# The last gate tile in two halves of 256 tokens, in two accumulator banks

## The chip, the cores and the metric

The kernel runs on one core of a Trainium2 chip. A core has TensorE (PE, the matrix engine), VectorE (DVE), ScalarE (ACT) and GpSimd (POOL), which each work through their own instructions in order and wait for one another by semaphores; SyncE (SP) issues most of the transfers. The metric is the time of the whole program on the device, in microseconds (us), as the median of several runs; lower is better.

## The reference

One decoder layer on 512 tokens of 2048 features, in float32. Nearly all of it (input projection, RWKV-7 mixing and attention, output projection, MLP) lies ahead of the stage that is changed. What the change touches is the last stage, the gated embedding and the final norm:

```python
    gate = jax.nn.sigmoid(rmsnorm(h, norm_ple[i]) @ w_ple_gate[i])
    h = h + gate * (p[i] @ w_ple_proj[i])
return rmsnorm(h, norm_final)
```

Here h is 512 x 2048, w_ple_gate 2048 x 2048, p 512 x 256 and w_ple_proj 256 x 2048.

## The kernel before

Activations are held with features on the 128 partitions and the 512 tokens along the row: h is 16 tiles of 128 features x 512 tokens. A matmul in float32 is made of three float32r products: each operand x is split into x_hi (rounded, by ScalarE) and x_lo = x - x_hi (by VectorE), and hi*hi, lo*hi and hi*lo are summed in one PSUM bank.

**The gate stage** makes 16 tiles (numbered 0 to 15 here). For each one, `gemm` (L567) does 16 x 3 matmuls of 128 x 512 into acc[tile % 2]. The weights of a tile come in two units of 8 slices, in slots 0 and 1 of w_raw. Each slot has one buffer: the next tile's unit is rounded by ScalarE (`hi_unit`, L1147) only when the matmuls of this tile that use the slot are done, then VectorE writes w_lo (`lo_unit`, L1581) and signals w_split. gemm waits for w_split slot by slot, so it can start on slot 0 while slot 1 is made. Behind each tile `embed` (L1079) does six matmuls of the embedding product into bank[tile % 2]; it waits for ple_split, the signal that VectorE has made the low part of that tile's slice of w_ple_proj (`ple_unit`, L2073).

**Element-wise work of a tile** (`gated`, on both engines): VectorE ev = acc * rstd (L2078); ScalarE gt = sigmoid(ev) (L1520); VectorE gt = gt * bank (L2083) and h = h + gt (L2085); ScalarE sq = h^2 (L1162) and h = h * norm_final (L1523). GpSimd sums sq over the tiles, save for tile 15.

**The order at the end** is written out by hand. On ScalarE and VectorE: tile 15's w_hi and w_lo units, `gated` of tile 14, then `ple_units`/`ple_unit` of tile 15 (pw_hi, pw_lo), then `gated` of tile 15. On TensorE: gemm of tile 15, embed of tile 15, then `turn_tokens` (L1092, 16 units of four transposes of h, L1107) for units 0 to 4, `sum_tokens` (L1113) over sumsq and over tile 15's sq, and units 5 to 15. Units 3 and 5 reuse acc[0] and acc[1], units 4 and 6 bank[0] and bank[1]. When the sums are there, VectorE and ScalarE make the inverse root (L2105, L1548 with a load of ScalarE's function table, L2107), then scale the transposed units into ot, and SyncE stores the 16 units.

Of the kernel before, what the change touches and what calls it, by code (L numbers as in the profile page):

```python
# [32 lines left out]
ALU = mybir.AluOpType  # L33
ACT = mybir.ActivationFunctionType
# [4 lines left out]
T = 512  # L39
KT = D // P  # L40
# [64 lines left out]
def build(nc, x, p, norm_mix, w_in, mu_shift, w0, w2, a0, a2, g2, k_k, k_a, r_k, gn_w, gn_b, b_f, q_norm,  # L105
# [38 lines left out]
    ev = sb("ev", [P, 2, T], top)
# [13 lines left out]
    acc = [nc.alloc_psum_tensor(f"acc{i}", [P, T], F32) for i in range(2)]  # L158
    bank = [nc.alloc_psum_tensor(f"bank{i}", [P, T], F32) for i in range(6)]
# [198 lines left out]
    with nc.Block() as block:  # L358
# [202 lines left out]
        def _(pe):  # L561
# [4 lines left out]
            mm = nc.tensor.matmul  # L566
# [65 lines left out]
            for k in range(2):  # L632
                last = nc.tensor.transpose(bank[4][:, k * P:(k + 1) * P], prow[:, k, :], ident)
# [111 lines left out]
            i = NPAIR - 1  # L745
# [334 lines left out]
            def embed(i, b):  # L1080
                pe.wait_ge(sg("p_split"), 1)
                pe.wait_ge(sg("ple_split"), 2 * i + b + 3)
                pe.wait_ge(sg("ple_taken"), 2 * i + b + 1)
                for k in range(2):
                    mm(bank[b][:, :], pw_hi[:, b, k, :], p_hi[:, k, :], start=k == 0, stop=False)
                    mm(bank[b][:, :], pw_hi[:, b, k, :], p_lo[:, k, :], start=False, stop=False)
                    last = mm(bank[b][:, :], pw_lo[:, b, k, :], p_hi[:, k, :], start=False, stop=k == 1)
                last.then_inc(sg("ple_done"), 1)

            tiles(M_GATE, 2, b_hi, b_lo, ready=(3 + FG) * KT, after=embed, beside=prepare)  # L1090
            tiles(M_GATE + 2, KT - 2, b_hi, b_lo, after=lambda i, b: embed(i + 1, b))
            def turn_tokens(u):  # L1092

                cb, q = u // 4, u % 4
                pe.wait_ge(sg("final_ready"), 4 * cb + 4)
                if u == 3:
                    pe.wait_ge(sg("acc_taken"), 1 + M_GATE + KT)
                if u == 4:
                    pe.wait_ge(sg("ple_taken"), 1 + KT)
                if u == 5:  # L1100
                    pe.wait_ge(sg("acc_taken"), 2 + M_GATE + KT)
                if u == 6:
                    pe.wait_ge(sg("ple_taken"), 2 + KT)
                if u >= 7:
                    pe.wait_ge(sg("out_ready_odd" if u % 2 == 0 else "out_ready_even"), (u - 7) // 2 + 1)
                for j in range(4):
                    last = nc.tensor.transpose(turn_banks[u % 7][:, j * P:(j + 1) * P], h[:, 4 * cb + j, q * P:(q + 1) * P], ident)  # L1107
                last.then_inc(sg("final_transposed"), 1)
# [7 lines left out]
            for u in range(5):  # L1116
                turn_tokens(u)
            pe.wait_ge(sg("squares_summed"), 1 + KT * 4)
            sum_tokens(sumsq, True)
            pe.wait_ge(sg("squares_ready"), 4 * KT)  # L1120
            sum_tokens(sq[:, 1, :], False).then_inc(sg("sumsq_spread"), 1)
            for u in range(5, KT):
                turn_tokens(u)
# [3 lines left out]
        def _(act):  # L1127
# [7 lines left out]
            A = nc.scalar.activation  # L1135
# [234 lines left out]
            i = NPAIR - 1  # L1370
# [147 lines left out]
            def gated(i, b):  # L1518
                act.wait_ge(sg("gate_scaled"), 2 * i + (b + 1))
                A(gt[:, b, :], ev[:, b, :], ACT.Sigmoid).then_inc(sg("gate_ready"), 1)  # L1520
                fold(None, None, 2 * i + b, 2 * i + (b + 3 * KT), b, gains=False)
                f = bass.ds(2 * i + b, 1)
                A(h[:, f, :], h[:, f, :], ACT.Copy, scale=pc("norm_final", 2 * i + b)).then_inc(sg("final_ready"), 1)  # L1523
# [17 lines left out]
            i = KT // 2 - 1  # L1541
# [14 lines left out]
        def _(dve):  # L1556
            V = nc.vector
# [307 lines left out]
            i = NPAIR - 1  # L1865
# [209 lines left out]
            def gated(i, b):  # L2075
                n = 2 * i + b
                dve.wait_ge(sg("unit_done"), i * 4 + (2 + Z_ODD + 2 * (M_GATE + b + 1)))
                V.tensor_tensor(ev[:, b, :], acc[b][:, :], rstd[:, :], ALU.mult).then_inc(sg("acc_taken"), 1)  # L2078
                dve.wait_ge(sg("acc_taken"), 2 * i + (M_GATE + b + 3))
                dve.sem_inc(sg("gate_scaled"), 1)  # L2080
                dve.wait_ge(sg("gate_ready"), n + 1)
                dve.wait_ge(sg("ple_done"), n + 3)
                V.tensor_tensor(gt[:, b, :], gt[:, b, :], bank[b][:, :], ALU.mult).then_inc(sg("ple_taken"), 1)  # L2083
                dve.wait_ge(sg("ple_taken"), n + 3)
                V.tensor_tensor(h[:, bass.ds(n, 1), :], h[:, bass.ds(n, 1), :], gt[:, b:b + 1, :], ALU.add).then_inc(sg("h_ready"), 1)  # L2085
# [12 lines left out]
            i = KT // 2 - 1  # L2098
# [1 line left out]
            next_units(i, M_GATE)  # L2100
            gated(i, 0)
            ple_unit(2 * i + 1, 1)
            gated(i, 1)
            dve.wait_ge(sg("sumsq_spread"), 4)
            V.tensor_scalar(token_rstd[:, :], bank[3][:, 0:T // P], 1.0 / D, EPS, ALU.mult, ALU.add).then_inc(sg("mean_square_ready"), 1)  # L2105
            dve.wait_ge(sg("rms_ready"), 4)
# [158 lines left out]
```

## Time and profile before

| | us |
|---|---|
| median of 3 runs (2703.8 to 2706.95) | 2704.3 |
| span of the profiled execution | 2702.8 |
| TensorE busy in it | 2625.3 |
| VectorE, ScalarE, GpSimd busy | 1232.4, 896.8, 192.4 |
| last matmul of gate tile 15 starts at | 2681.69 |
| root of the final norm starts at | 2687.68 |

The profiled execution's span runs from its first instruction to its last; the median of the timed runs is 1.5 us above it. Matmuls are pipelined, so a record of 0.39 us stands for one that starts 0.227 us after the one before.

### The profile page before, as it was taken

What the parts mean: (1) busy time and instruction counts of PE and PEld (TensorE: products, weight loads), DVE (VectorE), ACT (ScalarE), POOL (GpSimd) and SP (SyncE); (2) the same over time, 40 slices, a digit from 0 to 9 for tenths busy, and PEclk for the clock granted to TensorE, in tenths of its full rate; (3) what the DMA queues carried; (4) which work ended last, traced back from release to release, by engine and by line L of the source; (5) the groups of instructions that cost most, each with busy time, mean ns of one, the idle gap of its engine ahead of it and who ended that gap; (6) DMA issues with size and microseconds to landing.
All of it is one profiled execution on the core that took longest, in us unless ns stands there. A gap on an engine that the chain in (4) does not pass through costs nothing.

```text
span 2702.8 us, 45881 instructions
## 1 busy us (share of the span) xinstructions
PE 2625.3 (97%) x17810; PEld 2130.0 (79%) x17810; DVE 1232.4 (46%) x1638; ACT 896.8 (33%) x1338; POOL 192.4 (7%) x219
## 2 busy tenths in 40 slices
PE   7999999999688999999999999999999999999998
PEld 5777777777577678888888888888888888888887
DVE  5566676666644555443223442234422344334443
ACT  4443444444456324222122221222212122233333
POOL 0000000000233002000000000000000000011100
PEclk9999999999899999999999999999999999999999
DMA  7555444555523333333333333333333333333333
GB/s 201 152 153 162 141 141 143 164 162 149 189 87 105 112 99 95 99 100 94 94 100 93 101 94 95 99 93 101 93 96 98 94 100 93 98 96 107 95 97 105
DMA packets 524569, 310.26 MB, mean 115 GB/s; under 512 B 56501, under 2 KB 500903, under 8 KB 523495
## 3 DMA queue, kind: packets, MB, share of 16 engines
q1 hardware_dynamic: 475063, 265.15, 34.3%
q0 software_dynamic: 9264, 31.04, 3.3%
q10 hardware_dynamic: 40192, 13.40, 1.8%
q8 instruction: 32, 0.52, 0.1%
q14 instruction: 18, 0.15, 0.0%
HBM read 273.24 MB, written 36.31 MB: 115 GB/s over the span
## 4 chain that ended last, share of the span: by engine, by line
issue 53%; PE 35%; DVE 4%; ACT 3%; DMA 2%; POOL 1%; SPq 1%; POOLq 0%; DVEq 0%; ACTq 0%
PE acc L578 7%; PE acc L580 7%; PE acc L579 7%; PE acc L985 2%; PE acc L987 2%; PE acc L986 2%; ACT w_hi L1147 1%; POOL sumsq L2126 1%; PE bank L766 1%; PE acc L776 1%; PE bank L776 1%; DVE pr L1710 1%; PE bank L795 1%; DVE mx L1712 1%; PE bank L786 1%
## 5 line engine op out<-in xcount | busy, mean ns | idle before, releaser
L1581 DVE TENSOR_TENSOR w_lo<-w_raw,w_hi 128x1024 fp32r<-128x1024 f32 x420 | 521.5, 1242 | 1111.3 <-ACT w_hi L1147 1110.4
L1147 ACT ACTIVATE w_hi<-w_raw 128x1024 fp32r<-128x1024 f32 x420 | 444.5, 1058 | 1149.3 <-PE acc L580 1111.7
L578 PE MATMUL acc<-a_hi,w_hi 128*128 128x512 f32 x1824 | 719.9, 395 | 2.2 <-DVE w_lo L1581 2.1
L580 PE MATMUL acc<-a_hi,w_lo 128*128 128x512 f32 x1824 | 711.0, 390 | 0.0
L579 PE MATMUL acc<-a_lo,w_hi 128*128 128x512 f32 x1824 | 710.8, 390 | 0.0
L578 PE MATMUL acc<-b_hi,w_hi 128*128 128x512 f32 x1280 | 498.4, 389 | 0.0
L579 PE MATMUL acc<-b_lo,w_hi 128*128 128x512 f32 x1280 | 497.9, 389 | 0.0
L580 PE MATMUL acc<-b_hi,w_lo 128*128 128x512 f32 x1280 | 497.9, 389 | 0.0
L578 PEld LDWEIGHTS acc<-a_hi,w_hi 128*128 128x128 f32 x1824 | 342.8, 188 | 98.0 <-issue 22.4
L580 PEld LDWEIGHTS acc<-a_hi,w_lo 128*128 128x128 f32 x1824 | 342.8, 188 | 72.0
L579 PEld LDWEIGHTS acc<-a_lo,w_hi 128*128 128x128 f32 x1824 | 343.0, 188 | 71.6 <-issue 1.9
L579 PEld LDWEIGHTS acc<-b_lo,w_hi 128*128 128x128 f32 x1280 | 240.3, 188 | 50.2 <-issue 0.2
L578 PEld LDWEIGHTS acc<-b_hi,w_hi 128*128 128x128 f32 x1280 | 240.3, 188 | 50.2 <-issue 0.2
L580 PEld LDWEIGHTS acc<-b_hi,w_lo 128*128 128x128 f32 x1280 | 240.3, 188 | 49.6
L2126 POOL TENSOR_TENSOR sumsq<-sumsq,sq 128x512 f32<-128x512 f32 x47 | 66.6, 1418 | 1630.1 <-ACT sq L1162 1630.1
L985 PE MATMUL acc<-a_hi,w_hi 128*128 128x512 f32 x256 | 104.2, 407 | 0.6 <-DVE w_lo L1581 0.6
L987 PE MATMUL acc<-a_hi,w_lo 128*128 128x512 f32 x256 | 99.9, 390 | 0.0
L986 PE MATMUL acc<-a_lo,w_hi 128*128 128x512 f32 x256 | 99.8, 390 | 0.0
L1497 ACT ACTIVATE a_hi<-sq 128x512 f32 (+1 forms) x64 | 40.5, 632 | 178.6 <-DVE sq L2050 178.6
L2052 DVE TENSOR_TENSOR a_lo<-sq,a_hi 128x512 f32 (+1 forms) x64 | 44.3, 692 | 63.8 <-ACT a_hi L1497 63.8
L1233 ACT ACTIVATE pr<-pr,nmx 128x128 f32<-128x128 f32 (+1 forms) x64 | 36.0, 562 | 95.9 <-DVE nmx L1713 95.9
L2023 DVE TENSOR_TENSOR h<-h,acc 128x512 f32 x80 | 54.5, 681 | 12.3 <-PE acc L987 12.3
(297 smaller groups left out, 2032.9 us busy)
## 6 DMA issues: line engine op xcount, KB each, us to landing
w_raw<-in_w_ff SPq DMA_DIRECT2D x256, 512.0 KB, 4.0
w_raw<-in_w_in SPq DMA_DIRECT2D x100, 512.0 KB, 3.8
w_raw<-in_w_out SPq DMA_DIRECT2D x32, 512.0 KB, 4.1
w_raw<-in_w_ple_gate SPq DMA_DIRECT2D x32, 512.0 KB, 4.0
z_d<-ev POOLq DMA_DIRECT2D x50, 256.0 KB, 3.5
x_c<-ab_d SPq DMA_DIRECT2D x8, 1024.0 KB, 4.9
ab_d<-ab ACTq DMA_DIRECT2D x7, 1024.0 KB, 7.2
x_t<-ab_d SPq DMA_DIRECT2D x9, 512.0 KB, 3.6
```

The costliest lines, as they stand in the source:

```text
L578: mm(dst, wh, hi[:, kt, :], start=kt == 0, stop=False)
L579: mm(dst, wh, lo[:, kt, :], start=False, stop=False)
L580: last = mm(dst, wl, hi[:, kt, :], start=False, stop=kt == KT - 1)
L776: last = mm(low(dst[g])[o, j, :], lhs(i, g * H + j), rhs(i, g * H + j), start=lv == 1 and j == 0, stop=lv > 1 or j == H - 1, skip_group_ch ...
L985: mm(acc[b][:, :], wh, a_hi[:, k0 + k, :], start=k == 0, stop=False)
L986: mm(acc[b][:, :], wh, a_lo[:, k0 + k, :], start=False, stop=False)
L987: last = mm(acc[b][:, :], wl, a_hi[:, k0 + k, :], start=False, stop=k == UK - 1)
L1147: A(w_hi[:, s, :, :], w_raw[:, s, :, :], ACT.Copy).then_inc(sg("w_hi_ready"), 1)
L1581: V.tensor_tensor(w_lo[:, s, :, 0:width], w_raw[:, s, :, 0:width], w_hi[:, s, :, 0:width].bitcast(F32), ALU.subtract).then_inc(sg("w_split ...
L2023: V.tensor_tensor(h[:, bass.ds(2 * i + b, 1), :], h[:, bass.ds(2 * i + b, 1), :], acc[b][:, :].rearrange("p (a t) -> p a t", a=1), ALU.add ...
L2052: V.tensor_tensor(a_lo[:, bass.ds(2 * i + b, 1), :], sq[:, b:b + 1, :], a_hi[:, bass.ds(2 * i + b, 1), :].bitcast(F32), ALU.subtract).then ...
L2126: G.tensor_tensor(sumsq[:, :], sumsq[:, :], sq[:, b, :], ALU.add).then_inc(sg("squares_summed"), 1)
```

## The change

Tile 14 is now multiplied outside the loop, as before, followed by its embedding product. Tile 15 is then multiplied in two halves of 256 tokens: tokens 0 to 255 into acc[1], with their six embedding matmuls into bank[1], and tokens 256 to 511 into acc[0] and bank[0]. The waits of the tile (acc_taken, ple_taken, ple_split, and w_split of both slots) stand ahead of the first half. ScalarE and VectorE do their work on tile 15 by halves. Units 3 to 6 of the turn wait for the signals that VectorE gives after both halves. Four semaphores used early in the program (narrow_split, odd_ready, f_prepared, narrow_hi_ready) are used again for the halves (AGAIN): half_scaled, half_weighed, half_grown and half_gate_ready.

```diff
@@ tensor
-            tiles(M_GATE + 2, KT - 2, b_hi, b_lo, after=lambda i, b: embed(i + 1, b))
+            tiles(M_GATE + 2, KT - 4, b_hi, b_lo, after=lambda i, b: embed(i + 1, b))
+            pe.wait_ge(sg("acc_taken"), M_GATE + KT - 1)
+            gemm(acc[0][:, :], b_hi, b_lo, Z_ODD + 2 * (M_GATE + KT - 2))
+            embed(KT // 2 - 1, 0)
+            pe.wait_ge(sg("acc_taken"), M_GATE + KT)
+            pe.wait_ge(sg("ple_taken"), KT)
+            pe.wait_ge(sg("ple_split"), KT + 2)
+            for s in range(2):
+                pe.wait_ge(sg("w_split"), Z_ODD + 2 * (M_GATE + KT - 1) + s + 3)
+            for t, dst in zip(token_halves, (acc[1], acc[0])):
+                if dst is acc[0]:
+                    pe.wait_ge(sg("acc_taken"), M_GATE + KT + 1)
+                for kt in range(KT):
+                    wh, wl = w_hi[:, kt // UK, kt % UK, :], w_lo[:, kt // UK, kt % UK, :]
+                    mm(dst[:, t], wh, b_hi[:, kt, t], start=kt == 0, stop=False)
+                    mm(dst[:, t], wh, b_lo[:, kt, t], start=False, stop=False)
+                    last = mm(dst[:, t], wl, b_hi[:, kt, t], start=False, stop=kt == KT - 1)
+                last.then_inc(sg("unit_done"), 1)
+                if dst is acc[0]:
+                    pe.wait_ge(sg("ple_taken"), KT + 1)
+                beside = bank[1] if dst is acc[1] else bank[0]
+                for k in range(2):
+                    mm(beside[:, t], pw_hi[:, 1, k, :], p_hi[:, k, t], start=k == 0, stop=False)
...
+                last.then_inc(sg("ple_done"), 1)
...
-                pe.wait_ge(sg("final_ready"), 4 * cb + 4)
+                pe.wait_ge(sg("final_ready"), 4 * cb + (4 if cb < 3 or q < 2 else 5))
                 if u == 3:
-                    pe.wait_ge(sg("acc_taken"), 1 + M_GATE + KT)
+                    pe.wait_ge(sg("acc_taken"), 2 + M_GATE + KT)
                 if u == 4:
-                    pe.wait_ge(sg("ple_taken"), 1 + KT)
+                    pe.wait_ge(sg("ple_taken"), 2 + KT)
@@ scalar
-            gated(i, 1)
+            act.wait_ge(sg("squares_summed"), 4 * KT)
+            for a, t in enumerate(token_halves):
+                act.wait_ge(sg("half_scaled"), past("half_scaled") + a + 1)
+                A(gt[:, 1, t], ev[:, 1, t], ACT.Sigmoid).then_inc(sg("half_gate_ready"), 1)
+            for a, t in enumerate(token_halves):
+                act.wait_ge(sg("half_grown"), past("half_grown") + a + 1)
+                A(sq[:, 1, t], h[:, KT - 1, t], ACT.Square).then_inc(sg("squares_ready"), 1)
+                A(h[:, KT - 1, t], h[:, KT - 1, t], ACT.Copy, scale=pc("norm_final", KT - 1)).then_inc(sg("final_ready"), 1)
@@ vector
-            gated(i, 1)
+            for a, t in enumerate(token_halves):
+                dve.wait_ge(sg("unit_done"), 2 + Z_ODD + 2 * (M_GATE + KT) - 1 + a)
+                V.tensor_tensor(ev[:, 1, t], acc[1 - a][:, t], rstd[:, t], ALU.mult).then_inc(sg("half_scaled"), 1)
...
+                V.tensor_tensor(gt[:, 1, t], gt[:, 1, t], bank[1 - a][:, t], ALU.mult).then_inc(sg("half_weighed"), 1)
...
+                V.tensor_tensor(h[:, KT - 1, t], h[:, KT - 1, t], gt[:, 1, t], ALU.add).then_inc(sg("half_grown"), 1)
+            dve.sem_inc(sg("acc_taken"), 1)
+            dve.sem_inc(sg("ple_taken"), 1)
```

TensorE where tile 14's embedding product (bank0) ends and tile 15's gemm begins; before:

```order
L1086 MATMUL bank0<-p_lo_143,pw_hi_145 128x512
L1087 MATMUL bank0<-p_hi_142,pw_lo_146 128x512
L590 REGISTER_ALU
L572 REGISTER_ALU [waits acc_taken]
L578 MATMUL acc1<-b_hi_51,w_hi_55 128x512 [waits w_split]
L579 MATMUL acc1<-b_lo_52,w_hi_55 128x512
L580 MATMUL acc1<-b_hi_51,w_lo_56 128x512
```

and now (lines are numbered by the changed file):

```order
L1095 MATMUL bank0<-p_hi_142,pw_lo_146 128x512
L1093 MATMUL bank0<-p_hi_142,pw_hi_145 128x512
L1094 MATMUL bank0<-p_lo_143,pw_hi_145 128x512
L1095 MATMUL bank0<-p_hi_142,pw_lo_146 128x512
L1113 MATMUL acc1<-b_hi_51,w_hi_55 128x256 [waits w_split,ple_split,ple_taken,acc_taken]
L1114 MATMUL acc1<-b_lo_52,w_hi_55 128x256
L1115 MATMUL acc1<-b_hi_51,w_lo_56 128x256
L1113 MATMUL acc1<-b_hi_51,w_hi_55 128x256
```

The first matmul of tile 15 waited for acc_taken and for w_split of its slot; now it stands behind ple_taken, ple_split and both slots' w_split as well.

VectorE, where tile 14's element-wise work ends and tile 15's begins; before:

```order
L2085 TENSOR_TENSOR h_53<-h_53,gt_148 128x512 [waits ple_taken]
L2073 TENSOR_TENSOR pw_lo_146<-pw_144,pw_hi_145 128x256 [waits ple_hi_ready]
L2078 TENSOR_TENSOR ev_60<-acc1,rstd_57 128x512 [waits unit_done]
L2083 TENSOR_TENSOR gt_148<-gt_148,bank1 128x512 [waits acc_taken,ple_done,gate_ready]
L2085 TENSOR_TENSOR h_53<-h_53,gt_148 128x512 [waits ple_taken]
L2105 TENSOR_SCALAR token_rstd_150<-bank3 128x4 [waits sumsq_spread]
L2107 RECIPROCAL token_rstd_150<-token_rstd_150 128x4 [waits rms_ready]
```

and now:

```order
L2126 TENSOR_TENSOR h_53<-h_53,gt_148 128x512 [waits ple_taken]
L2114 TENSOR_TENSOR pw_lo_146<-pw_144,pw_hi_145 128x256 [waits ple_hi_ready]
L2146 TENSOR_TENSOR ev_60<-acc1,rstd_57 128x256 [waits unit_done]
L2149 TENSOR_TENSOR gt_148<-gt_148,bank1 128x256 [waits ple_done,narrow_hi_ready]
L2151 TENSOR_TENSOR h_53<-h_53,gt_148 128x256 [waits odd_ready]
L2146 TENSOR_TENSOR ev_60<-acc0,rstd_57 128x256 [waits unit_done]
L2149 TENSOR_TENSOR gt_148<-gt_148,bank0 128x256 [waits ple_done,narrow_hi_ready]
L2151 TENSOR_TENSOR h_53<-h_53,gt_148 128x256 [waits odd_ready]
L2155 TENSOR_SCALAR token_rstd_150<-bank3 128x4 [waits sumsq_spread]
```

pw_lo, which gives ple_split for tile 15, stands in the same place as before, behind tile 14's last step; the three steps of tile 15 have become six of 256 columns.

ScalarE at the same place, before:

```order
L1528 ACTIVATE pw_hi_145<-pw_144 128x256 [waits ple_done,ple_landed1]
L1520 ACTIVATE gt_148<-ev_60 128x512 [waits gate_scaled]
L1162 ACTIVATE sq_59<-h_53 128x512 [waits h_ready,squares_summed]
L1523 ACTIVATE h_53<-h_53,par_64 128x512
L1548 ACT_TABLE_LOAD
L1548 ACTIVATE token_rstd_150<-token_rstd_150 128x4 [waits mean_square_ready]
```

and now:

```order
L1562 ACTIVATE pw_hi_145<-pw_144 128x256 [waits ple_done,ple_landed1]
L1583 ACTIVATE gt_148<-ev_60 128x256 [waits narrow_split,squares_summed]
L1583 ACTIVATE gt_148<-ev_60 128x256 [waits narrow_split]
L1586 ACTIVATE sq_59<-h_53 128x256 [waits f_prepared]
L1587 ACTIVATE h_53<-h_53,par_64 128x256
L1586 ACTIVATE sq_59<-h_53 128x256 [waits f_prepared]
L1587 ACTIVATE h_53<-h_53,par_64 128x256
L1589 ACT_TABLE_LOAD
L1589 ACTIVATE token_rstd_150<-token_rstd_150 128x4 [waits mean_square_ready]
```

Both sigmoids stand ahead of the first half's square; the table load still follows the last scaling of h.

## Rows read from the trace of the kernel before

**Rows 1.** the page: span, busy time, weight loads (line, engine, shape, busy, mean ns).
```profile
span 2702.8 us, 45881 instructions
...
PE 2625.3 (97%) x17810; PEld 2130.0 (79%) x17810; DVE 1232.4 (46%) x1638; ACT 896.8 (33%) x1338; POOL 192.4 (7%) x219
...
L580 PEld LDWEIGHTS acc<-b_hi,w_lo 128*128 128x128 f32 x1280 | 240.3, 188 | 49.6
```

**Rows 2.** timeline (start us, us, instruction), tile 14's end into tile 15.
```profile
2669.45 0.39 PE L580 MATMUL acc<-b_hi,w_lo 128*128 128x512 f32 x1
...
2670.81 0.39 PE L1087 MATMUL bank<-p_hi,pw_lo 128*128 128x512 f32 x1
...
2671.03 1.23 DVE L1581 TENSOR_TENSOR w_lo<-w_raw,w_hi 128x1024 fp32r<-128x1024 f32 x1 [4.13 <-ACT w_hi L1147]
...
2672.18 0.68 DVE L2078 TENSOR_TENSOR ev<-acc,rstd 128x512 f32<-128x512 f32 x1
...
2674.34 0.69 DVE L2085 TENSOR_TENSOR h<-h,gt 128x512 f32<-128x512 f32 x1
...
2675.71 0.71 ACT L1523 ACTIVATE h<-h,par 128x512 f32<-128x512 f32 x1
...
2676.32 0.40 ACT L1528 ACTIVATE pw_hi<-pw 128x256 fp32r<-128x256 f32 x1
...
2676.76 0.70 DVE L2073 TENSOR_TENSOR pw_lo<-pw,pw_hi 128x256 fp32r<-128x256 f32 x1 [1.73 <-ACT pw_hi L1528]
```

**Rows 3.** timeline of the tail, from tile 15's last matmul.
```profile
2681.69 0.39 PE L580 MATMUL acc<-b_hi,w_lo 128*128 128x512 f32 x1
...
2682.12 0.69 DVE L2078 TENSOR_TENSOR ev<-acc,rstd 128x512 f32<-128x512 f32 x1 [4.66 <-PE acc L580]
...
2682.90 0.63 ACT L1520 ACTIVATE gt<-ev 128x512 f32<-128x512 f32 x1 [6.18 <-DVEq L2080]
2683.05 0.39 PE L1087 MATMUL bank<-p_hi,pw_lo 128*128 128x512 f32 x1
...
2683.29 1.47 PE L1107 MATMUL bank<-cst,h 128*128 128x128 f32 x12
...
2684.29 0.69 DVE L2085 TENSOR_TENSOR h<-h,gt 128x512 f32<-128x512 f32 x1
...
2684.59 0.60 PE L1107 MATMUL acc<-cst,h 128*128 128x128 f32 x4
...
2685.47 0.95 PE L1113 MATMUL bank<-cst,sumsq 128*128 128x1 f32 x8
...
2686.38 1.28 ACT L1548 ACT_TABLE_LOAD   x1
...
2687.35 0.16 DVE L2105 TENSOR_SCALAR token_rstd<-bank 128x4 f32<-128x4 f32 x1 [2.37 <-PE bank L1113]
...
2687.68 0.21 ACT L1548 ACTIVATE token_rstd<-token_rstd 128x4 f32<-128x4 f32 x1
...
2688.84 10.40 SPq L556 DMA_DIRECT2D out<-ot  x16
```

**Rows 4.** groups by form, VectorE (busy us, mean ns).
```profile
L1887 DVE TENSOR_TENSOR gb<-bank,cst 128x256 f32<-128x256 f32 x16 | 6.0, 420 | 9.5 <-PE bank L786 9.5
```

**Rows 5.** groups by form, ScalarE.
```profile
L1528 ACT ACTIVATE pw_hi<-pw 128x256 fp32r<-128x256 f32 x16 | 6.4, 402 | 0.0
```

**Rows 6.** timeline of TensorE around a short idle time at 88 us.
```profile
88.82 1.06 PE L656 MATMUL bank<-cst,f 16*128 16x16 f32 x8 [1.20 <-DVE f L1683]
...
92.50 0.63 PE L578 MATMUL acc<-a_hi,w_hi 128*128 128x512 f32 x1
92.92 0.57 PE L579 MATMUL acc<-a_lo,w_hi 128*128 128x512 f32 x1
```

**Rows 7.** windows there (length; busy by engine; granted clock, DMA share, GB/s).
```profile
89.88:93.30 3.42, 3.42 (x8) 2.73 (x9) 3.31 (x6) 0.22 (x1) 0.54 (x1) 0.50 0.33 55
```

**Rows 8.** waits of TensorE (us in total, times, longest us).
```profile
PE acc L776 <- issue: 3.4, 3, 2.3
```

More of the change, by code:

```diff
@@ L53 @@
 NEG = -1e30
+AGAIN = {"half_scaled": ("narrow_split", 1), "half_weighed": ("odd_ready", 1), "half_grown": ("f_prepared", 1), "half_gate_ready": ("narrow_hi_ready", 1)}
 Z_TILES = 50
@@ L110, in sg @@
     def sg(name):
+        name = AGAIN[name][0] if name in AGAIN else name
         if name not in sems:
@@ L114, in sg, with past @@
         return sems[name]
+    def past(name):
+        return AGAIN[name][1]
     def sb(name, shape, where, dt=F32):
@@ L346, in build @@
     M_GATE = M_FF + FG * 2 * KT
+    token_halves = (slice(0, T // 2), slice(T // 2, T))
     turn_banks = [bank[2], bank[4], bank[5], acc[0], bank[0], acc[1], bank[1]]
@@ L1090, in _ @@
             tiles(M_GATE, 2, b_hi, b_lo, ready=(3 + FG) * KT, after=embed, beside=prepare)
-            tiles(M_GATE + 2, KT - 2, b_hi, b_lo, after=lambda i, b: embed(i + 1, b))
+            tiles(M_GATE + 2, KT - 4, b_hi, b_lo, after=lambda i, b: embed(i + 1, b))
[21 more added lines that the diff above has]
+                    mm(beside[:, t], pw_hi[:, 1, k, :], p_hi[:, k, t], start=k == 0, stop=False)
+                    mm(beside[:, t], pw_hi[:, 1, k, :], p_lo[:, k, t], start=False, stop=False)
+                    last = mm(beside[:, t], pw_lo[:, 1, k, :], p_hi[:, k, t], start=False, stop=k == 1)
+                last.then_inc(sg("ple_done"), 1)
             def turn_tokens(u):
                 cb, q = u // 4, u % 4
-                pe.wait_ge(sg("final_ready"), 4 * cb + 4)
+                pe.wait_ge(sg("final_ready"), 4 * cb + (4 if cb < 3 or q < 2 else 5))
                 if u == 3:
-                    pe.wait_ge(sg("acc_taken"), 1 + M_GATE + KT)
+                    pe.wait_ge(sg("acc_taken"), 2 + M_GATE + KT)
                 if u == 4:
-                    pe.wait_ge(sg("ple_taken"), 1 + KT)
+                    pe.wait_ge(sg("ple_taken"), 2 + KT)
                 if u == 5:
@@ L1119, in _ @@
             sum_tokens(sumsq, True)
-            pe.wait_ge(sg("squares_ready"), 4 * KT)
+            pe.wait_ge(sg("squares_ready"), 4 * KT + 1)
             sum_tokens(sq[:, 1, :], False).then_inc(sg("sumsq_spread"), 1)
@@ L2102, in _ @@
             ple_unit(2 * i + 1, 1)
-            gated(i, 1)
+            for a, t in enumerate(token_halves):
+                dve.wait_ge(sg("unit_done"), 2 + Z_ODD + 2 * (M_GATE + KT) - 1 + a)
+                V.tensor_tensor(ev[:, 1, t], acc[1 - a][:, t], rstd[:, t], ALU.mult).then_inc(sg("half_scaled"), 1)
+                dve.wait_ge(sg("half_gate_ready"), past("half_gate_ready") + a + 1)
+                dve.wait_ge(sg("ple_done"), KT + 2 + a)
+                V.tensor_tensor(gt[:, 1, t], gt[:, 1, t], bank[1 - a][:, t], ALU.mult).then_inc(sg("half_weighed"), 1)
+                dve.wait_ge(sg("half_weighed"), past("half_weighed") + a + 1)
+                V.tensor_tensor(h[:, KT - 1, t], h[:, KT - 1, t], gt[:, 1, t], ALU.add).then_inc(sg("half_grown"), 1)
+            dve.sem_inc(sg("acc_taken"), 1)
+            dve.sem_inc(sg("ple_taken"), 1)
             dve.wait_ge(sg("sumsq_spread"), 4)
```

## The prediction

> **What bounds the kernel now.** The page comes first: TensorE is busy 2625.3 of 2702.8 us [rows 1], so up to the last gate tile whatever holds TensorE up is paid in full. Then the timeline of the seam between gate tiles 14 and 15 [rows 2]: the last embedding matmul of tile 14 starts at 2670.81 and the last of tile 15's 48 matmuls at 2681.69 [rows 3], which is 48 steps in 10.88 us, 0.227 us each, with no gap. While TensorE runs, the other two engines finish tile 14: w_lo of the second slot ends at 2671.03 + 1.23 = 2672.26, ev starts at 2672.18, h is added by 2675.03, ScalarE scales h until about 2676.4, makes pw_hi until 2676.72, and VectorE ends pw_lo for tile 15 at 2676.76 + 0.70 = 2677.46 [rows 2]. Nobody needs pw_lo before 2681.9, when tile 15's embedding product begins; the slack is 4.4 us.
>
> Last the tail [rows 3]. Two chains start at tile 15's last matmul. One is element-wise (ev, gt, gt, h, sq, h) and ends with the table load, from 2682.12 to 2686.38 + 1.28 = 2687.66. The other is TensorE's: embedding until 2683.05, three units of transposes from 2683.29, two more from 2684.59, the sums from 2685.47, and VectorE's mean square from 2687.35 to 2687.51. Both end within 0.15 us of each other, and the root starts at 2687.68. From 2688.84 on SyncE issues 16 stores over 10.40 us and the span ends at 2702.8. I take that stretch as fixed: it moves with the root.
>
> **The change part by part.** All times are in the profiled execution's frame, where the span is 2702.8; the median of the runs is 1.5 us above it, and I add the result to the median.
>
> 1. *The wait for ple_split moves ahead of the tile.* Before, tile 15's first matmul started one step behind 2670.81, at 2671.04. Now it stands behind both slots' w_split (2672.26) and behind ple_split, and the latter comes last: 2677.46 [rows 2]. Nothing that leads to pw_lo depends on tile 15: VectorE and ScalarE finish tile 14 first by their own order, from acc[0] and bank[0], and these are ready as before. So nothing makes it earlier. From signal to first matmul I count 0.3 us: 0.04 us is what lies between a matmul's end (2681.69 + 0.39) and VectorE's start at 2682.12 [rows 3], and a weight load's record is 0.188 us long [rows 1]. First matmul at 2677.76: **+6.7 us**. Queued behind the waiting instruction are all of tile 15 and the tail, so this is on the path in full.
>
> 2. *96 matmuls of 256 columns instead of 48 of 512, and the first half's embedding among them.* No matmul of this form is in the trace. Half of 0.227 is 0.1135, the lower bound. Each brings its own load of 128 x 128 weights, though. Transposes with the same loads pass at (2684.59 - 2683.29)/12 = 0.108 us, and eight one-column matmuls, which are hardly more than their loads, take 0.95 us, at most 0.119 each [rows 3]. So loads alone allow about 0.11 to 0.12. The upper bound is the load's record, 0.188 [rows 1], if loads could not overlap each other at all. I take 0.120: 512 columns at 2.4 GHz are 0.213 us, so 0.013 of the 0.227 does not go with the columns, and 256 columns make 0.107 + 0.013. From first to last gate matmul there are now 48 + 6 + 48 - 1 = 101 steps, 12.1 us, where there were 47 of 0.227, 10.7 us: **+1.5 us**. The bounds give +0.8 and +8.3.
>
> The Trainium skill, page "TensorE: Matmul & The Clock Gate", section "Back-to-back issue gap", puts a lone stream at N/2.4 + 2.5 ns, and adds that in a stream of load and matmul pairs both set the spacing. By its formula 256 columns take 0.109 us, and the sum would be 1.1 us lower. For 512 columns it says 0.216 where this trace shows 0.227, so the row decides.
>
> 3. *The second embedding product is shorter.* Behind the last gate matmul stood six steps of 0.227 (to 2683.05 [rows 3]), now six of 0.120: **-0.6 us**.
>
> 4. *Element-wise work of the last half.* A VectorE step of 256 columns takes 0.42 us [rows 4] where one of 512 takes 0.69; a ScalarE step 0.40 [rows 5] where it took 0.63. From the last gate matmul's start: end after about 0.3, ev to 0.76, gt on ScalarE to 1.25, gt and h on VectorE to about 2.2, against 2684.98 - 2681.69 = 3.3 before; ScalarE then squares and scales, and its table load ends near 4.5, against 6.0 before. The 1.5 us gained here are hardly used, because TensorE's chain is late next. The first half's steps lie beside the second half's matmuls and cost nothing.
>
> 5. *Unit 3 of the turn now waits for VectorE's acc_taken after both halves.* TensorE gets there 0.7 + 1.4 = 2.2 us after the last gate matmul, and the signal comes at about 2.2 too: **+0.1 us**, units 4 to 6 nothing. From there TensorE's chain is as before, and since the table load is out of its way the root follows the mean square (2687.51) by 0.09 instead of 0.17: **-0.1 us**.
>
> Sum so far: 6.7 + 1.5 - 0.6 + 0.1 - 0.1 = 7.6 us.
>
> 6. *The clock.* TensorE will stand idle for about 6.7 us. At 88 us it did nothing for 1.20 us and then only eight 16-column matmuls from 88.82 [rows 6]; the granted clock of the next stretch, 89.88 to 93.30, was 0.50, the 1.2 GHz level [rows 7], and in it matmuls of 512 columns came every 0.42 us [rows 6]. A longer idle time should bring the same. Halved columns at half clock take 0.213, so a stretch of 3.4 us at that level loses 3.4 x (1 - 0.120/0.213) = **+1.5 us**. Bounds: 0, if the stretch at the low level falls within the idle time, and 3.0 for two such stretches.
>
> The same page, section "Why this matters for your kernels", advises against idle gaps between bursts of matmuls for this reason; the rows at 88 us agree.
>
> Total: 7.6 + 1.5 = **9.1 us**; 2704.3 + 9.1 = 2713.4, with a span near 2711.9. The gain aimed at by halving (steps 3 and 4) can't exceed the 6.0 us between last gate matmul and root, and TensorE's own chain leaves 0.6 of it.
>
> **The rivals.**
> - *The wait costs nothing* (the other side: not slower). If ple_split for tile 15 were given before TensorE arrives, at 2671, only steps 2 to 5 would count, 0.9 us: 2705.2. For it speaks only that pw is a small piece of work; against it stands pw_lo's row at 2676.76, with its place in VectorE's order unchanged. It decides from pw_lo ending before about 2673.8: then the stall is 3.0 us, and with 0.9 and 1.5 the sum is at 5.4, the 0.2% named below. With w_split alone left (2672.26) it would be 1.3 us more. 5%.
> - *The weight loads set the pace* at 0.188 us: 101 x 0.068 = 6.9 us more in step 2, 0.4 us more in step 3: about 2720.7. The one-column matmuls speak against it. 7%.
> - *The clock stays at its upper level*: 2711.9. The idle time is five times that of the rows at 88 us, so little speaks for it, save that the low stretch may lie within the wait. 13%.
> - *Instruction supply.* Tiles 14 and 15 are now straight code behind a loop, 324 more load and matmul instructions. In the straight code of the recurrence TensorE stood up to 2.3 us on "issue", with nothing to wait for [rows 8]. Here it has 6.7 us of idle time to be supplied in, but leaving the loop before tile 14 isn't covered: up to 2.3 us more, 2715.7. 7%.
>
> **How the numbers follow.** The forecast, 2713.4, has the remaining 68%. A measurement of this kernel can tell about 0.2%, 5.4 us, from no change, so the line is at 2709.7. Low end: the lower pace (0.7 us less) and no low clock (1.5 less) give 2711.2; 1.2 us below that for the spread of the runs: 2710. High end: a pace of 0.135 (1.5 more), a second low stretch (1.5 more) and a short stall on supply (1.6 more): 2718. Outside are the first two rivals and some tails. Slower by over 0.2%: 93%; within: 6%; faster: 1%, since even no stall and the lowest pace give a few tenths.
>
> **What would show it.** In the trace after: TensorE idle from about 2671 to 2677.8, released by VectorE's pw_lo (step 1); starts of the 128 x 256 matmuls 0.120 us apart, or 0.213 in a stretch with clock 0.50 (steps 2, 6); unit 3 starting where VectorE ends its last addition of h (step 5); the mean square, not the table load, last before the root. The forecast is wrong if the first of them is missing: all else together stays under 3 us.

## The result and the profile after

The changed kernel took 2715.29 us in the median of 5 runs (2710.05 to 2716.41), the kernel before beside it 2703.8 (2702.51 to 2706.95): slower by 11.5 us, or 0.42%, by the medians. The ratio estimated from all the runs is 1.0035, 95% interval 1.0023 to 1.0048, which is 9.5 us (6.2 to 13.0). The forecast was 9.1. Three more sets of runs of the changed kernel, each beside the kernel before, gave 10.3, 12.2 and 9.5 us by the medians and 11.1, 10.3 and 10.3 by the ratios.

The profiled execution's span is 2714.8 us, 12.0 over that of before. The two traces are best compared by one segment, since everything of the change lies in it: from the start of tile 14's last embedding matmul to the start of the root of the final norm on ScalarE. Before it is 2687.68 - 2670.81 = 16.87 us [rows 2, 3].

The timeline of the seam after (start us, us, instruction; lines are those of the changed file), to be read beside [rows 2]:

```profile
2673.67 0.39 PE L1095 MATMUL bank<-p_hi,pw_lo 128*128 128x512 f32 x1
2673.89 1.23 DVE L1622 TENSOR_TENSOR w_lo<-w_raw,w_hi 128x1024 fp32r<-128x1024 f32 x1 [4.13 <-ACT w_hi L1181]
...
2677.19 0.69 DVE L2126 TENSOR_TENSOR h<-h,gt 128x512 f32<-128x512 f32 x1
...
2678.56 0.70 ACT L1557 ACTIVATE h<-h,par 128x512 f32<-128x512 f32 x1
...
2679.61 0.68 DVE L2114 TENSOR_TENSOR pw_lo<-pw,pw_hi 128x256 fp32r<-128x256 f32 x1 [1.72 <-ACT pw_hi L1562]
...
2680.49 0.55 PE L1113 MATMUL acc<-b_hi,w_hi 128*128 128x256 f32 x1 [6.43 <-issue]
...
2680.84 0.41 PE L1114 MATMUL acc<-b_lo,w_hi 128*128 128x256 f32 x1
```

VectorE and ScalarE do what they did before at the same distances; pw_lo ends at 2679.61 + 0.68 = 2680.29, and TensorE's first matmul of tile 15 starts at 2680.49, 6.82 us behind tile 14's last embedding matmul, where it was 0.23. The profile puts the 6.43 us of idle time down to "issue", not to VectorE, though the instruction waits for ple_split and three other signals. Why it does so, no run here settles. Nothing in the row names pw_lo; the order of events does, and experiment e1 below shows it.

The matmuls that follow, and the clock that they had (windows: length, busy time by engine, granted clock, DMA share, GB/s):

```profile
2682.97 0.41 PE L1115 MATMUL acc<-b_hi,w_lo 128*128 128x256 f32 x1
2683.19 0.41 PE L1113 MATMUL acc<-b_hi,w_hi 128*128 128x256 f32 x1
...
2684.89 0.36 PE L1115 MATMUL acc<-b_hi,w_lo 128*128 128x256 f32 x1
2685.09 0.28 PE L1113 MATMUL acc<-b_hi,w_hi 128*128 128x256 f32 x1
2685.21 0.28 PE L1114 MATMUL acc<-b_lo,w_hi 128*128 128x256 f32 x1
```

```profile
2673.90:2680.49 6.59, 0.16 (x1) 0.03 (x1) 3.87 (x5) 2.18 (x4) 1.27 (x1) 0.83 0.00 0
2680.49:2685.09 4.60, 4.60 (x21) 4.60 (x22) 0.00 (x0) 0.00 (x0) 0.00 (x0) 0.50 0.02 5
2685.09:2689.00 3.91, 3.91 (x35) 3.91 (x34) 0.42 (x1) 0.00 (x0) 0.00 (x0) 1.00 0.00 0
```

For 4.6 us behind the wait the granted clock was 0.50, the 1.2 GHz level, and matmuls of 256 columns came every 0.213 us; from 2685.09 on it was 1.00, and they came every 0.120. The clock had already fallen inside the idle time: 0.83 on average over the 6.59 us before the first matmul. Windows with other bounds show where; the second pair is from another trace of the changed kernel (a0_again), in which tile 14's last embedding matmul starts at 2671.04 and tile 15's first gate matmul at 2677.85:

```profile
2674.06:2678.20 4.14, 0.00 (x1) 0.00 (x0) 3.04 (x4) 0.80 (x2) 0.00 (x0) 1.00 0.00 0
2678.30:2685.00 6.70, 4.51 (x21) 4.54 (x22) 0.68 (x1) 1.27 (x3) 1.27 (x1) 0.50 0.02 4
```

```profile
2671.43:2674.00 2.57, 0.00 (x0) 0.00 (x0) 1.82 (x3) 0.63 (x1) 0.00 (x0) 1.00 0.00 0
2674.10:2680.80 6.70, 2.95 (x14) 2.98 (x15) 1.79 (x3) 1.55 (x3) 1.26 (x1) 0.50 0.01 4
```

In both the clock was at the lower level for 6.7 us and a little more. It fell 4.2 us into TensorE's idle time in the first trace and 2.6 us into it in the other, so that 4.5 and 2.95 us of these 6.7 lay on matmuls. The other two traces are in between (3.99 and 4.06).

The tail, to be read beside [rows 3]:

```profile
2694.68 0.28 PE L1115 MATMUL acc<-b_hi,w_lo 128*128 128x256 f32 x1
...
2695.00 0.42 DVE L2146 TENSOR_TENSOR ev<-acc,rstd 128x256 f32<-128x256 f32 x1 [4.63 <-PE acc L1115]
...
2695.40 0.28 PE L1123 MATMUL bank<-p_hi,pw_lo 128*128 128x256 f32 x1
...
2695.52 1.47 PE L1141 MATMUL bank<-cst,h 128*128 128x128 f32 x12
...
2696.36 0.42 DVE L2151 TENSOR_TENSOR h<-h,gt 128x256 f32<-128x256 f32 x1
...
2696.83 0.60 PE L1141 MATMUL acc<-cst,h 128*128 128x128 f32 x4
...
2697.66 1.28 ACT L1589 ACT_TABLE_LOAD   x1
...
2699.58 0.16 DVE L2155 TENSOR_SCALAR token_rstd<-bank 128x4 f32<-128x4 f32 x1 [2.79 <-PE bank L1147]
...
2699.78 0.20 ACT L1589 ACTIVATE token_rstd<-token_rstd 128x4 f32<-128x4 f32 x1 [0.84 <-DVE token_rstd L2155]
```

VectorE's steps of 256 columns take 0.42 us. The table load now ends at 2697.66 + 1.28 = 2698.94, and ScalarE waits for the mean square, which TensorE's sums give at 2699.58 + 0.16: TensorE's chain is last. Unit 3 (2696.83) starts right behind unit 2. From the root to the end of the span it is 15.0 us, before 15.1; over all fourteen traces it lies between 14.5 and 15.6.

Split at the first and at the last gate matmul of tile 15:

| us | wait, to the first gate matmul | first to last gate matmul | last to the root | segment |
|---|---|---|---|---|
| before | 0.23 | 10.65 | 5.99 | 16.87 |
| forecast | 6.95 | 13.6 | 5.4 | 26.0 |
| after | 6.82 | 14.19 | 5.10 | 26.11 |

So 9.24 of the 12.0 us between the two spans lie in the segment. Another 2.86 are there before it begins (2673.67 against 2670.81), more on them below, and behind the root it is 0.1 less.

### The profile page after: what moved, and what is told of

It is laid out like the page before. It is cut to its first block, busy times and chain, and to the rows that moved or that the text cites. A ratio compares the mean times of both kernels' runs of the same rounds, so it can differ in the third digit from the quotient of the medians.

```text
span 2714.8 us, 45989 instructions
## 1 busy us (share of the span) xinstructions
PE 2634.0 (97%) x17864; PEld 2139.3 (79%) x17864; DVE 1232.6 (45%) x1641; ACT 897.7 (33%) x1341; POOL 192.0 (7%) x219
## 4 chain that ended last, share of the span: by engine, by line
issue 53%; PE 36%; DVE 4%; ACT 3%; DMA 2%; POOL 1%; SPq 0%; POOLq 0%; DVEq 0%; ACTq 0%
PE acc L586 7%; PE acc L588 6%; PE acc L587 6%; PE acc L993 2%; PE acc L995 2%; PE acc L994 2%; ACT w_hi L1181 1%; PE bank L774 1%; POOL sumsq L2176 1%; PE acc L784 1%; PE bank L784 1%; PE bank L794 1%; DVE pr L1751 1%; PE bank L803 1%; DVE mx L1753 1%
## 5 line engine op out<-in xcount | busy, mean ns | idle before, releaser
L586 PE MATMUL acc<-b_hi,w_hi 128*128 128x512 f32 x1264 | 492.2, 389 | 0.0
L587 PE MATMUL acc<-b_lo,w_hi 128*128 128x512 f32 x1264 | 491.7, 389 | 0.0
L588 PE MATMUL acc<-b_hi,w_lo 128*128 128x512 f32 x1264 | 491.7, 389 | 0.0
L2064 DVE TENSOR_TENSOR h<-h,acc 128x512 f32 x80 | 54.5, 681 | 12.2 <-PE acc L995 12.2
```

What stands on the lines that cost most here:

```text
L586: mm(dst, wh, hi[:, kt, :], start=kt == 0, stop=False)
L587: mm(dst, wh, lo[:, kt, :], start=False, stop=False)
L588: last = mm(dst, wl, hi[:, kt, :], start=False, stop=kt == KT - 1)
L2064: V.tensor_tensor(h[:, bass.ds(2 * i + b, 1), :], h[:, bass.ds(2 * i + b, 1), :], acc[b][:, :].rearrange("p (a t) -> p a t", a=1), ALU.add ...
```

## The experiments

The times are medians beside runs of the kernel before on the same chip. The split of the segment is read from each run's trace as above. The differences of medians are the rougher measure: one and the same kernel gave +2.2 and +3.7 (e1_ple_late, e1_again), the changed one from +9.5 to +12.2. The segments of one kernel differ by 0.7 us at most, so the argument rests on them.

| kernel | wait | gate matmuls | to the root | segment | time - before, us | ratio (95%) |
|---|---|---|---|---|---|---|
| before, second trace (b0_before) | 0.23 | 10.65 | 5.98 | 16.86 | -0.8 | 0.9996 (0.9987 to 1.0005) |
| changed, again (a0_again) | 6.81 | 13.52 | 5.10 | 25.43 | +10.3 | 1.0041 (1.0023 to 1.0058) |
| changed, third (a1_more) | 6.82 | 13.99 | 5.10 | 25.91 | +12.2 | 1.0038 (1.0025 to 1.0052) |
| changed, fourth (a2_last) | 6.82 | 13.96 | 5.10 | 25.88 | +9.5 | 1.0038 (1.0025 to 1.0052) |
| e1_ple_late | 1.59 | 12.18 | 5.11 | 18.88 | +2.2 | 1.0008 (0.9998 to 1.0017) |
| e1_again | 1.59 | 12.19 | 5.10 | 18.88 | +3.7 | 1.0009 (1.0000 to 1.0018) |
| e2_slots | 0.23 | 12.93 | 5.10 | 18.26 | +2.6 | 1.0006 (0.9997 to 1.0016) |
| e3_wait_only | 6.71 | 13.65 | 5.97 | 26.33 | +9.4 | 1.0035 (1.0022 to 1.0047) |
| e4_peel_only | 0.22 | 10.66 | 5.98 | 16.86 | -0.8 | 0.9999 (0.9990 to 1.0008) |
| e5_filler | 6.70 | 12.21 | 5.10 | 24.01 | +6.2 | 1.0025 (1.0014 to 1.0036) |
| e6_sums_first | 0.22 | 12.92 | 4.27 | 17.41 | -0.7 | 0.9999 (0.9989 to 1.0008) |
| e8_embed_inside | 0.23 | 12.11 | 4.28 | 16.62 | -0.7 | 0.9999 (0.9990 to 1.0008) |

**e1: the changed kernel with the wait for ple_split later.**

```diff
-            pe.wait_ge(sg("ple_split"), KT + 2)
             for s in range(2):
                 pe.wait_ge(sg("w_split"), Z_ODD + 2 * (M_GATE + KT - 1) + s + 3)
...
                 last.then_inc(sg("unit_done"), 1)
...
+                if dst is acc[1]:
+                    pe.wait_ge(sg("ple_split"), KT + 2)
                 beside = bank[1] if dst is acc[1] else bank[0]
```

> The changed kernel with one line moved: the wait for ple_split stands behind the first half's 48 gate matmuls, just ahead of its embedding product. All times from the start of tile 14's last embedding matmul to the start of the root on ScalarE (16.87 us before, 26.11 after). Theory A (the early wait for ple_split and the low clock that it brings make the loss): TensorE waits for w_split of slot 1 only, first gate matmul about 1.7 us behind tile 14's last embedding matmul, no stretch at half clock, 19.3 us, and the program's time about 7 us under the changed kernel's. Theory B (the halved matmuls and the straight code make the loss): 26 us as in the changed kernel.

TensorE's timeline at the seam:

```profile
2670.70 0.39 PE L1095 MATMUL bank<-p_hi,pw_lo 128*128 128x512 f32 x1
2672.29 0.36 PE L1112 MATMUL acc<-b_hi,w_hi 128*128 128x256 f32 x1 [1.20 <-DVE w_lo L1623]
2672.48 0.28 PE L1113 MATMUL acc<-b_lo,w_hi 128*128 128x256 f32 x1
2672.60 0.28 PE L1114 MATMUL acc<-b_hi,w_lo 128*128 128x256 f32 x1
```

One moved line takes the wait from 6.82 to 1.59 us, and now the profile names what is left of it: w_lo of the second slot. The matmuls run at 0.120 from the start, with no stretch at half clock. The segment is 18.88 us (19.3 expected), 7.2 less than in the changed kernel, and the time is 2.2 us over the kernel before. A second set of runs (e1_again, expected below with a2_last) gave 18.88 again and 3.7.

**e2: both early waits undone.** As e1, and w_split is awaited slot by slot:

```diff
-            for s in range(2):
-                pe.wait_ge(sg("w_split"), Z_ODD + 2 * (M_GATE + KT - 1) + s + 3)
...
                 for kt in range(KT):
+                    if dst is acc[1] and kt % UK == 0:
+                        pe.wait_ge(sg("w_split"), Z_ODD + 2 * (M_GATE + KT - 1) + kt // UK + 3)
```

> The changed kernel with both early waits undone: ple_split behind the first half's matmuls, and w_split awaited slot by slot in the first half. Theory A: no idle time of TensorE at tile 15 at all; what is left are 96 matmuls of 0.120 instead of 48 of 0.227 (+1.5 with the first embedding) less the shorter second embedding (-0.6): 17.8 us from tile 14's last embedding matmul to the root, 0.9 over the kernel before, which the program's time can't tell from no change. Theory B: 26 us.

The wait ahead of the tile is gone, but the segment is 18.26 and not 17.8:

```profile
2671.44 0.28 PE L1112 MATMUL acc<-b_hi,w_hi 128*128 128x256 f32 x1
...
2677.07 0.28 PE L1114 MATMUL acc<-b_hi,w_lo 128*128 128x256 f32 x1
2677.91 0.39 PE L1122 MATMUL bank<-p_hi,pw_hi 128*128 128x256 f32 x1 [0.56 <-DVE pw_lo L2115]
```

The first half's 48 matmuls have all started 5.9 us behind tile 14's last embedding matmul, and pw_lo is ready 6.6 us behind it; TensorE stands 0.56 us ahead of the first embedding product. A halved tile asks for pw_lo half a tile sooner than a whole one does. I had not counted that.

**e3: the wait without the halves.** The kernel before, with its last two tiles outside the loop and one wait more:

```diff
-            tiles(M_GATE + 2, KT - 2, b_hi, b_lo, after=lambda i, b: embed(i + 1, b))
+            tiles(M_GATE + 2, KT - 4, b_hi, b_lo, after=lambda i, b: embed(i + 1, b))
+            for b in range(2):
+                m = M_GATE + KT - 2 + b
+                pe.wait_ge(sg("acc_taken"), m + 1)
+                if b:
+                    pe.wait_ge(sg("ple_split"), KT + 2)
+                gemm(acc[b][:, :], b_hi, b_lo, Z_ODD + 2 * m)
+                embed(KT // 2 - 1, b)
```

> The kernel before (one tile 15 of 512 columns) with its last two tiles outside the loop and the wait for ple_split placed ahead of tile 15. Theory A: first matmul of tile 15 about 6.8 us behind tile 14's last embedding matmul instead of 0.23, then 8 to 16 matmuls of 512 columns at 0.427: 16.87 + 6.7 + 1.6 to 3.2 = 25.2 to 26.8 us to the root, and a program 8 to 10 us slower than before. Theory B: 16.9 us, program as before.

```profile
2672.34 0.39 PE L1087 MATMUL bank<-p_hi,pw_lo 128*128 128x512 f32 x1
2679.05 0.77 PE L578 MATMUL acc<-b_hi,w_hi 128*128 128x512 f32 x1 [6.32 <-issue]
...
2680.04 0.63 PE L580 MATMUL acc<-b_hi,w_lo 128*128 128x512 f32 x1
2680.47 0.63 PE L578 MATMUL acc<-b_hi,w_hi 128*128 128x512 f32 x1
...
2685.65 0.40 PE L579 MATMUL acc<-b_lo,w_hi 128*128 128x512 f32 x1
2685.88 0.39 PE L580 MATMUL acc<-b_hi,w_lo 128*128 128x512 f32 x1
```

The wait alone, with 512 columns throughout, makes a loss of the same size: a segment of 26.33 us and 9.4 us in time. Its parts are not quite those of the changed kernel: 6.5 us of wait and 3.0 of low clock, where the changed kernel has 6.6 and 2.0, and 0.7 for the halves themselves (12.21 - 10.65 in the gate matmuls, as e5 below shows, less 0.89 in the tail). About 14 matmuls came every 0.427 us, as at 88 us in [rows 6], before the pace of 0.227 was back.

**e4: the straight code alone.** As e3, without its `if b:` wait.

> The kernel before with its last two tiles written outside the loop and nothing else changed (all waits in their places). If straight code behind the loop costs instruction supply, TensorE stands on issue at tile 14 or 15 and tile 14's last embedding matmul to the root takes over 17.5 us. If it costs nothing, as theory A has it, 16.9 us as before and the program's time as before.

The segment is 16.86 us, 0.01 from the kernel before, and TensorE stands nowhere in it. The rival of instruction supply is out here. Straight code as in the changed kernel, with the waits put later, is in e8 below: 0.23 us to the first gate matmul and 12.11 for 101 steps, with no idle time either.

**e5: the wait filled with matmuls.** The changed kernel, in which 27 matmuls whose results go unused stand ahead of the wait:

```diff
+            pe.wait_ge(sg("w_split"), Z_ODD + 2 * (M_GATE + KT - 1) + 3)
+            for n in range(27):
+                mm(bank[2][:, :], w_hi[:, 0, 0, :], b_hi[:, 0, :], start=True, stop=True)
             pe.wait_ge(sg("ple_split"), KT + 2)
```

> The changed kernel, in which TensorE fills its wait for ple_split with 27 matmuls of 128 x 512 into bank 2, whose results nobody uses (27 x 0.227 = 6.1 us, done before pw_lo is). The stall stays, the idle time goes. Clock theory: no half clock behind the wait, all 256-column matmuls at 0.120, and 26.1 - 2.0 = 24.1 us from tile 14's last embedding matmul to the root. If the low clock had another cause than the idle time (the narrower matmuls), it stays and with it 25.4 to 26.1 us.

```profile
2670.68 6.28 PE L1107 MATMUL bank<-b_hi,w_hi 128*128 128x512 f32 x27
2677.15 0.39 PE L1116 MATMUL acc<-b_hi,w_hi 128*128 128x256 f32 x1 [0.19 <-DVE pw_lo L2117]
...
2677.49 0.28 PE L1118 MATMUL acc<-b_hi,w_lo 128*128 128x256 f32 x1
2677.61 0.28 PE L1116 MATMUL acc<-b_hi,w_hi 128*128 128x256 f32 x1
```

```profile
2671.00:2676.00 5.00, 5.00 (x24) 4.14 (x23) 2.88 (x4) 1.82 (x4) 0.48 (x1) 1.00 0.00 0
2676.00:2681.00 5.00, 4.81 (x37) 4.31 (x36) 0.70 (x1) 0.36 (x2) 0.81 (x1) 1.00 0.00 2
```

The stall has stayed (6.70), the granted clock is 1.00 throughout, and the gate matmuls take 12.21 us instead of 14.19. Against the four traces of the changed kernel (13.52 to 14.19) the low clock costs 1.3 to 2.0 us. It comes with TensorE's standing still, not with the narrower matmuls. With work to do, the profile also names the releaser: VectorE's pw_lo, 0.19 us.

**e6: what holds the tail up.** As e2, with the sums ahead of units 3 and 4:

```diff
-            for u in range(5):
+            for u in range(3):
                 turn_tokens(u)
...
             sum_tokens(sq[:, 1, :], False).then_inc(sg("sumsq_spread"), 1)
-            for u in range(5, KT):
+            for u in range(3, KT):
```

> The kernel of e2_slots with TensorE's last part in another order: units 0 to 2, then the sums over sumsq and sq, then units 3 and up. Theory that in the changed kernel TensorE's own chain holds the root up, not the element-wise one: the mean square no longer comes last, the table load does, and the root starts 4.6 us behind the last gate matmul instead of 5.9: 18.3 - 1.3 = 17.0 us from tile 14's last embedding matmul to the root. If the element-wise chain held it up, 18.3 stays.

ScalarE's and VectorE's steps at the end of it:

```profile
2683.22 1.28 ACT L1590 ACT_TABLE_LOAD   x1
...
2684.27 0.16 DVE L2156 TENSOR_SCALAR token_rstd<-bank 128x4 f32<-128x4 f32 x1 [1.92 <-PE bank L1148]
...
2684.51 0.21 ACT L1590 ACTIVATE token_rstd<-token_rstd 128x4 f32<-128x4 f32 x1
```

From the last gate matmul to the root it is 4.27 us instead of 5.10: the table load ends at 2684.50 and the root starts at 2684.51, so the element-wise chain is last now, though only 0.07 us behind the mean square (2684.27 + 0.16). In the changed kernel 0.8 us of what the halves had gained there went to TensorE's order. The segment is 17.41, 0.85 under e2, where 1.3 were expected: I had counted from 5.9 us between last gate matmul and root, which is the kernel before, and e2 has 5.10. The 0.56 us of wait for pw_lo are in it as in e2.

**e8: the best order that I found.** As e6, with the first half's embedding product and its wait for ple_split after the first 24 matmuls of the second half:

```diff
+                    if a and kt == UK - 1:
+                        pe.wait_ge(sg("ple_split"), KT + 2)
+                        embed_half(bank[1], token_halves[0])
```

> As e6_sums_first, with the first half's embedding product placed after the first 24 matmuls of the second half, since in e2_slots TensorE waited 0.56 us for pw_lo ahead of it. Expected: no wait at tile 15, 16.4 us from tile 14's last embedding matmul to the root, 0.5 under the kernel before. The program's time can't show 0.5 us: same as before within 0.1%. If the first half's element-wise work is now too late for the second's, 17 us or more.

The segment is 16.62 us (16.4 expected), 0.25 under the kernel before. The time says "no change" (0.9999, 0.9990 to 1.0008), which is all it can say of 0.25 us. TensorE has no idle time in the tile; the root starts at 2685.21, behind the table load's end (2683.91 + 1.28) and not the mean square's (2684.96 + 0.16).

**The runs for the part ahead of the gate stage.** The kernel itself, changed and before, unedited:

> The changed kernel once more, for the part of its loss that lies ahead of the gate stage (2.9 us in the profiled runs, from tile 14's last embedding matmul at 2673.67 instead of 2670.81). If that part is chance (how long the clock is low in the recurrence stage), it comes out anywhere from -3 to +3 us here and the part from tile 14's last embedding matmul to the root is again 25 to 27 us. If it belongs to the change, it is 2 to 4 us again.

> The kernel before, run as an experiment, to have a second trace of it. Tile 14's last embedding matmul to the root: 16.9 us again. What lies ahead of it starts anywhere between 2667 and 2674, with the time that the clock is low in the recurrence. Against itself: ratio 1.000.

> The changed kernel a third time, beside the kernel before on the same chip. The segment from tile 14's last embedding matmul to the root should again be 6.8 (stall) + 12.1 to 14.4 (101 steps, of which 0 to 24 at 0.213) + 5.1 (tail) = 24.0 to 26.4 us. If the loss is all in that segment, the difference of the medians is 7 to 9.5 us; a median difference above 11 would say that something ahead of the gate stage costs too.

> The changed kernel once more, beside e1_again on one chip, for what lies ahead of the gate stage. In its three traces tile 14's last embedding matmul starts at 2673.67, 2671.04 and 2675.62, in those of all other kernels at 2667.1 to 2672.3. If that is chance, it starts anywhere between 2667 and 2676 here and the time is 9 us over the kernel before; if the changed kernel brings it, it is again over 2672 and the difference 11 us.

> The kernel of e1_ple_late once more (the changed kernel with the wait for ple_split behind the first half), as the partner of a2_last. Its code ahead of the gate stage is the same. From tile 14's last embedding matmul to the root 18.9 us, time 2 us over the kernel before; the difference to a2_last 7 us if only the segment counts, 9 if the part ahead of it is later there.

In a0_again the wait and the tail are the same to 0.01 us, and tile 14's last embedding matmul starts at 2671.04: the 2.9 us of the first trace are not there. In a1_more it starts at 2675.62 and the medians differ by 12.2 us, above the 11 that I had named as the limit (10.3 by the ratio, which is below it). The last two runs are for this: a2_last starts at 2670.59 with a difference of 9.5 us, e1_again, with the same code up to tile 15, at 2665.00. The two medians are 5.8 us apart, where 7 were expected if only the segment counts and 9 if the part ahead of it is later in the changed kernel. So by the marks set beforehand a0_again, a2_last and this pair speak for chance, a1_more's median against it. The traces already differ at the first sum for the MLP's norm (line 598 before, 606 after), by what they differ at tile 14. The first start in each row, for b0_before, a1_more and e1_again in turn:

```profile
L598 PE MATMUL bank<-sumsq,cst x4: 590/593/697, 1096.6 to 2492.7; 128*128 128x512 f32 x4
```

```profile
L606 PE MATMUL bank<-sumsq,cst x4: 590/593/697, 1100.3 to 2496.4; 128*128 128x512 f32 x4
```

```profile
L606 PE MATMUL bank<-sumsq,cst x4: 590/593/697, 1089.6 to 2485.7; 128*128 128x512 f32 x4
```

They get there 3.7 and 7.0 us apart (1096.6, 1100.3, 1089.6) in code that is the same. One thing that differs on the way is how long the clock is low. Windows from 690 to 760 us, of b0_before and of a1_more:

```profile
690.00:760.00 70.00, 43.31 (x1379) 35.59 (x1383) 34.99 (x69) 32.54 (x83) 19.76 (x17) 0.80 0.51 169
```

```profile
690.00:760.00 70.00, 43.59 (x1274) 35.84 (x1277) 34.61 (x67) 31.75 (x81) 19.82 (x17) 0.76 0.52 169
```

Granted clock 0.80 and 0.76. It is not the whole of it: in the first trace of the changed kernel the same window has 0.71, lower than both, and that trace reaches the sum at 1098.2, 2.1 us ahead of a1_more. At tile 14's last embedding matmul the fourteen traces spread over 10.6 us. The four of the changed kernel lie at 2670.6 to 2675.6, the other ten at 2665.0 to 2672.3.

## Why the prediction was right

**The wait (step 1)** was forecast at +6.7 us and came out at 6.82 - 0.23 = +6.6, to 0.01 the same in all four traces. It came from a sum of two rows and the order of the program: pw_lo's end, and that nothing ahead of it depends on tile 15. e1 shows that this wait makes it, e3 that it makes it without the halves. The first rival (the wait costs nothing) is out. e1 is its case with w_split alone left, for which the prediction had 2.2 us: the segment is 2.0 over before. From pw_lo's end to the first matmul it was 0.20 us where 0.3 were counted.

**The pace of 256 columns (step 2)** was taken at 0.120 us from the 0.227 of 512 columns and the 0.108 of transposes. Measured: 12.21 us for 101 steps in e5, 0.121. The weight-load rival (0.188) is out: the one-column matmuls of [rows 3] had said so. The formula of the Trainium skill for an isolated matmul ("TensorE: Matmul & The Clock Gate", section "Back-to-back issue gap") gives 0.109 and would have made 101 steps 1.2 us too short; this case's rows decide for 0.120.

**The second embedding product, the element-wise work and unit 3 (steps 3 to 5)** were to shorten the way from last gate matmul to root by 0.6 us in sum, to 5.4; it is 5.10. Unit 3 does not wait at all, which I had put at 0.1, though the margin is thin: VectorE's last addition ends at 2696.78 and unit 3 starts at 2696.83. TensorE's way from the start of its last embedding matmul to the mean square is 4.18 us instead of 4.30, which I had taken as unchanged. That is the length of the last embedding matmul itself: the transposes start 0.12 us behind it and not 0.24. Step 3 counted six shorter steps, and there are seven. That TensorE's chain, not the table load, would be late next was right, and e6 shows it by removing it.

**The clock (step 6)** was put at +1.5 us for one stretch of 3.4 us, all of it on matmuls, and over four traces it cost 1.3 to 2.0. That the low clock would come, and what a microsecond of it costs, was right. The length was wrong, and so was its place: the clock was low for 6.7 us and a little more in each of the four traces, and it fell within the idle time, so that only 2.95 to 4.5 of the 6.7 us lay on matmuls. These times 1 - 0.120/0.213 give the 1.3 to 2.0. The prediction had the bound of two stretches (3.0) and that of none (0, the stretch within the wait); its 1.5 came out near because two errors, one each way, nearly cancel. That is luck. When the clock falls within the wait differs from trace to trace, and no run here says why. The rival of a full clock is out; e5 is its picture, and its 24.01 us lie 7.1 over before, against the 7.6 I had for it.

**The instruction supply** has no part: e4.

**The sum.** Segment by forecast 16.87 + 9.1 = 26.0, measured 26.11, 25.43, 25.91 and 25.88. The measured median lies 1.9 us over the forecast. That excess is not in the segment, and the 9.1 us lie within the interval of the ratio (6.2 to 13.0), so it may be nothing. The four segments exceed before by 9.0 us on average, the four differences of medians by 10.9, the four ratios by 10.3: 1.9 or 1.3 us are left over. The traces point at the stages ahead, where the four of the changed kernel are 3.1 us later than the other ten on average (tile 14's last embedding matmul at 2672.7 against 2669.6). The code there is the same, and single traces spread over 10.6 us. I have no mechanism by which a wait in the last tile could reach back, and four traces can't exclude chance; this stays open.

## What to carry to other kernels

When a tile is split so that its consumers can start sooner, every wait of the tile is met sooner too: look for each one's last producer in the trace before moving it, and leave it as late as the data allow. Here one line, put ahead of the tile, cost 6.6 us of waiting and then 1.3 to 2.0 us of half clock. The halving itself cost more than it gained until both TensorE's tail order and the place of the first embedding product were changed with it (e2 +1.4 us in the segment, e6 +0.5, e8 -0.25), and the time of the whole program can't show the last of these. Work out both chains of a tail before shortening one: they ended within 0.15 us of each other, so of 1.7 us taken from the element-wise chain only 0.9 reached the root.

## What the runs showed of the hardware

- float32r matmuls with a new 128 x 128 weight load each: 0.227 us apart for 512 columns and 0.120 for 256 at the 2.4 GHz level (clock 1.00), 0.427 and 0.213 at the 1.2 GHz level (0.50). The extra 0.013 per matmul at the upper level is not there at the lower.
- TensorE's clock fell during an idle time of 6.4 us, 2.6 us into it in one trace and 4.2 in another, and was low for 6.7 us and a little more, of which 2.95 to 4.5 us lay on matmuls in four traces. With 27 unused matmuls in the wait it didn't fall (e5). An idle time of 1.20 us with dense matmuls behind it left it up (e1), though at 88 us, [rows 6, 7], 1.20 us with some narrow matmuls behind it were followed by a low stretch.
- A TensorE wait was listed as "issue" when the row was 6.43 us of idle time, and as VectorE's pw_lo when matmuls stood ahead of it (e5): an "issue" in the waits can hide a semaphore. e3 shows the same for 6.32 us.
